# Branch B's recurrence: one piece of other TensorE work moved from between the two halves of the score products to behind them

### What does this kernel compute?

```
def _hgrn2(q, f_pre, i, lb, norm_g):
    ...
    k = (1.0 - lb) * jax.nn.sigmoid(-f_pre)
    log_f = jnp.log1p(-k)
    ...
    def step(S, inp):
        q_c, k_c, v_c, lf_c = inp
        b = jnp.cumsum(lf_c, axis=2)
        rel = jnp.where(causal, b[:, :, :, None, :] - b[:, :, None, :, :], -jnp.inf)
        scores = jnp.sum(q_c[:, :, :, None, :] * k_c[:, :, None, :, :] * jnp.exp(rel), -1)
        o = (jnp.einsum('bhts,bhsv->bhtv', scores, v_c)
             + jnp.einsum('bhtk,bhkv->bhtv', q_c * jnp.exp(b), S))
        b_end = b[:, :, -1:, :]
        S = (jnp.exp(b_end)[:, :, 0, :, None] * S
             + jnp.einsum('bhsk,bhsv->bhkv', k_c * jnp.exp(b_end - b), v_c))
        return S, o
    ...
...
    merged = sum(merge_gates[:, :, b_i] * (branches[b_i] @ w_branch[l, b_i]) for b_i in range(N_BRANCH))
```

### Which lines change?

The piece between the two halves is taken out, and the call behind the scores issues five pieces in place of four. The number and the order of the pieces stay; the signal `s_b_scores_done` stays on the last score product.

```diff
                 for j in range(2):
-                    if j == 1:
-                        fill(1)
                     for l in range(NLOW):
                         for nb in range(4):
                             for hh, r in enumerate(halves):
...
                 last.then_inc(s_b_scores_done, 1)
-                fill(4)
+                fill(5)
                 pe.wait_ge(s_b_p_ready, 10 * i + 10)
```

### Where does the old version spend its time?

How to read it: one execution, slowest core, us unless ns; L and a number is a source line. 1 busy time by engine, 2 the same in 40 slices (tenths; PEclk the granted TensorE clock), 3 DMA queues, 4 the chain that set the end, 5 groups by cost and what they waited for, 6 DMA issues and landing times.

```text
span 1106.6 us, 23043 instructions
## 1 busy us (share of the span) xinstructions
PE 1075.6 (97%) x9992; PEld 830.4 (75%) x9992; DVE 595.6 (54%) x1068; ACT 319.9 (29%) x533; POOL 375.6 (34%) x343
## 2 busy tenths in 40 slices
PE   7999999999999999999999999999999999999997
PEld 5686787767677777777777786877878777887885
DVE  3768933986555332343443118647778587423543
ACT  4545113321521221221221033144545341001221
POOL 1431533312356312212212233244434239762000
PEclk9999999999999999999999999999999999999999
DMA  9700111200100101101111021120101126412221
GB/s 352 259 20 9 48 50 47 76 29 24 40 26 26 49 25 35 40 25 36 37 29 31 28 68 33 44 58 26 50 25 37 39 68 242 143 39 95 95 76 58
DMA packets 80133, 70.28 MB, mean 64 GB/s; under 512 B 4128, under 2 KB 68896, under 8 KB 80032
## 3 DMA queue, kind: packets, MB, share of 16 engines
q1 hardware_dynamic: 74560, 49.34, 14.3%
q10 hardware_dynamic: 5472, 19.47, 4.8%
HBM read 64.60 MB, written 4.19 MB: 62 GB/s over the span
## 4 chain that ended last, share of the span: by engine, by line
PE 88%; DVE 7%; POOL 2%; DMA 1%; ACT 1%; issue 1%; SPq 1%; DVEq 0%; ACTq 0%; POOLq 0%
PE bank L591 53%; PE bank L1104 8%; PE bank L640 8%; PE bank L692 2%; PE bank L1059 1%; DVE slots L1678 1%; PE bank L919 1%; PE bank L915 1%; DMA slots<-in_w_mod 1%; PE bank L797 1%; PE bank L861 1%; PE bank L884 1%; DVE slots L1662 1%; PE bank L972 1%; POOL y_lo L477 1%
## 5 line engine op out<-in xcount | busy, mean ns | idle before, releaser
L591 PE MATMUL bank<-hn_hi,w_hi 128*128 128x512 f32 x880 | 363.0, 412 | 5.8 <-ACT slots L1216 2.3
L591 PE MATMUL bank<-hn_lo,w_hi 128*128 128x512 f32 x880 | 344.4, 391 | 0.0
L591 PE MATMUL bank<-hn_hi,w_lo 128*128 128x512 f32 x880 | 343.8, 391 | 0.0
L506 POOL CAST w_hi<-w_raw 128x512 fp32r<-128x512 f32 x110 | 87.0, 791 | 556.6 <-PE bank L591 556.6
L591 PEld LDWEIGHTS bank<-hn_hi,w_hi 128*128 128x128 f32 x880 | 165.3, 188 | 47.7 <-issue 6.9
L591 PEld LDWEIGHTS bank<-hn_hi,w_lo 128*128 128x128 f32 x880 | 165.6, 188 | 36.4
L591 PEld LDWEIGHTS bank<-hn_lo,w_hi 128*128 128x128 f32 x880 | 165.8, 188 | 32.0 <-issue 1.9
L508 POOL TENSOR_TENSOR w_lo<-w_raw,w_hi 128x512 fp32r<-128x512 f32 x110 | 156.2, 1420 | 8.8
L1238 ACT ACTIVATE stage<-bank 128x512 f32<-128x512 f32 x64 | 37.2, 598 | 160.8 <-PE bank L591 141.9
L1216 ACT ACTIVATE slots<-bank 128x512 f32<-128x512 f32 x42 | 24.6, 598 | 123.0 <-PE bank L591 123.0
L1837 DVE TENSOR_TENSOR stage<-stage,bank 128x512 f32<-128x512 f32 x48 | 33.0, 687 | 49.8 <-PE bank L640 48.6
(11 more groups left out here) (329 smaller groups left out, 1604.9 us busy)
## 6 DMA issues: line engine op xcount, KB each, us to landing
w_raw<-in_w_in SPq DMA_DIRECT2D x110, 256.0 KB, 2.8
slots<-in_w_mod SPq DMA_DIRECT2D x16, 512.0 KB, 11.4
slots<-in_x SPq DMA_DIRECT2D x8, 512.0 KB, 9.6
w_branch<-in_w_branch SPq DMA_DIRECT2D x32, 128.0 KB, 2.6
slots<-in_w_mod ACTq DMA_DIRECT2D x8, 512.0 KB, 5.4
slots<-in_w_out ACTq DMA_DIRECT2D x8, 512.0 KB, 6.3
xr<-in_x ACTq DMA_DIRECT2D x8, 512.0 KB, 3.5
out<-xr ACTq DMA_DIRECT2D x8, 512.0 KB, 2.6
```

The source lines that it names most:

```text
L506: nc.gpsimd.tensor_copy(w_hi[p][:, :, :], w_raw[p][:, :, :]).then_inc(s_pool_step, 1)
L591: last = mm(o, w[p][:, k4, :], h[:, k, n * HALF:(n + 1) * HALF], start=(p == 0 and k4 == 0 and q == 0), stop=(p == 1 and k4 == 3 and q == 2))
```

### What were the times without the change?

| what | value |
|---|---|
| runs, median | 1107.57 us |
| profiled execution, span | 1106.6 us |
| PE busy | 1075.6 us, 97% of the span, 9992 products |
| PEld busy (weight loads) | 830.4 us, 9992 loads |
| granted TensorE clock | 9 tenths or more in all 40 slices |
| chain that ended last | PE 88%, DVE 7%, issue 1% |
| instruction queue q8 | 79 packets, 1.29 MB, 0.5% of 16 engines' span |
| the recurrence of B | about 742 to 885 us |
| products of line 1059 | 1536, first at 743.5 us, last at 880.2 us |

### What was predicted before the run?

The prediction took TensorE, busy 97% of the span, to bound the kernel. Longer gaps of 6.4 us less 1.6 us saved made 4.8 us slower, forecast as 1112.2 us, range 1106.0 to 1115.0 us.

### Did it help?

New time over old: 1.0064, so slower.

The changed kernel took 1115.54 us (median of 6 runs, 1111.41 to 1116.65) where the kernel before took 1107.44 us (6 runs, 1106.29 to 1109.70). The ratio is 1.0064, with a 95% interval from 1.0052 to 1.0076: slower (the two medians alone give 1.0073). The runs of the changed kernel spread widely, and their mean granted clocks go with it: 0.995 in the two of 1111.41 and 1112.52 us, 0.992 or 0.993 in the four from 1115.17 to 1116.65 us.

What follows compares the result with a forecast made beforehand.

Steps and rivals of the forecast that it cites:

- The mechanism: In the score products of branch B, four 3.6 us-total gaps were read as TensorE's instruction stream, arriving in packets, falling behind.
- The growth of the gaps: In four of eight blocks, removing the middle piece lengthens each gap by about 1.60 us, 6.4 us in all.
- The saving: Between score halves, one change-over to large products and one back go, an estimated 0.2 us in each of 8 blocks, 1.6 us.
- the sum: For the whole kernel, gap growth less the change-over saving: 6.4 - 1.6 = 4.8 us slower.
- earlier scores would buy nothing: In the recurrence, scores done 1.6 us sooner gain nothing, since TensorE doesn't wait for their sums.

### Why was the prediction right, and where its sizes were off?

The main cause: the piece between the halves covered the arrival of TensorE's next instruction packet. Without it the four gaps in the score products grew from 3.6 to 10.6 us, and behind three of them TensorE ran for a while at 1.2 GHz, which cost another 4.4 us.

- **The mechanism was right.** The prediction read the four idle stretches of 0.8 to 1.0 us, which nothing in the profile released, as the instruction stream falling behind. Shown by moving the packet borders alone: 128 more entries in TensorE's stream ahead of everything sent the four gaps from the second, fourth, fifth and seventh block to the first, third, sixth and eighth, at 2.3 to 2.8 us each. If TensorE's entries in a trace are numbered in order of start, each of the 16 gaps in four traces ends at an entry that leaves 193 when divided by 256, and an instruction packet starts 2.4 to 3.0 us before each gap ends.
- The Trainium skill (Runtime: NRT & Kernel Launch, Instruction fetch mechanics) says that the stream is refilled in blocks of 16 KiB, 256 instructions, the next one fetched while the current one runs, and that the cost of a border is mostly hidden. The traces agree on the block (16,384 bytes, multiples of 256) and differ on the cost: up to 2.83 us stood open here.
- **The growth of the gaps was nearly right in size.** Forecast were 4 x 1.60 = 6.4 us, measured 7.1 us. With half a piece left between the halves the gaps summed to 6.4 us, with two pieces to nothing (one wait of 0.16 us just behind the scores was left), so the covering works by the length of the work. The delay behind it hardly varies: in the four traces with gaps it is 3.6 to 4.2 us from the entry 256 before to the one that ends the gap, with none, half or all of the piece in between. The packet's transfer itself takes 0.9 to 1.5 us, and TensorE goes on 1.2 to 1.6 us after its end; what fills that time no run shows.
- **The saving was too small.** For the change-overs between large and small products 0.2 us a block was put in; a block without a gap got 0.39 us shorter. Of this 0.15 us is the burst itself, which now runs on (1.64 us in place of 0.84 + 0.95), and the rest lies in the large products. In eight blocks that is 3.1 us and not 1.6.
- **What the sum left out is the clock.** It took the time after a gap to be what it was before. But the granted clock fell to 0.50 to 0.54 in the first 2 us behind three of the gaps, and the same 30 products took 8.27 to 8.65 us in place of 7.04. With the growth of 7.1, the clock's 4.4 and the saving of 3.1 us the sum is 8.4 us, against 1115.54 - 1107.44 = 8.1 us between the medians. Without the clock it is 4.0 us: the forecast of 4.8 us lacked this term above all, and its errors in growth and saving, 0.7 and 1.5 us, partly cancel. The clock's term is that of one profiled execution; the six runs lie between 1111.41 and 1116.65 us, the slower ones at a lower mean granted clock. In the kernel before the term wasn't to be seen: behind its gaps, none over 0.97 us, the clock stayed at 1.00.
- **The forecast and its range.** The way and the order of size were right, but the median of 1115.54 us lies 0.5 us above the upper end of the range, 1106.0 to 1115.0 us. The forecast of 1112.2 us is also not quite its own sum: 1107.57 + 4.8 is 1112.4.
- **That earlier scores would buy nothing was right**: between the blocks' scores and their ends TensorE waited for no other engine, before or after; only the gaps stood on its path.

What stays open is when exactly the clock falls. With half a piece between the halves it fell behind gaps of 1.61 and 1.83 us and stayed up behind 1.39 and 1.58; in the changed kernel it stayed up behind one of 2.81 us.

### What carries over to other kernels?

A long run of tiny products with a weight load each can outrun TensorE's own instruction stream; idle time released by nothing, in only some of a loop's equal rounds, is the sign to look for. Large products placed inside such a run were worth more here than the same products behind it, because they use few instructions while the next packet arrives: from none over one piece to two between the halves the kernel went from 1115.5 over 1107.4 to 1104.0 us. When a change lengthens an idle stretch of TensorE, the granted clock behind it belongs in the sum.

### What did the runs show of the hardware that was not expected?

- The clock can fall to 1.2 GHz behind a gap of 1.61 us, as it did with half a piece between the halves. The products behind that gap then took 1.43 us longer, so the loss was nearly as large as the gap.
- Which rounds of a loop stand is set by how many instructions lie ahead of them in the program: 128 entries more at the start of the kernel moved every gap to another block of a recurrence that begins some 740 us later.
- A border between two packets, which comes at every 256th entry, does not make a gap by itself. In the changed kernel the third and the eighth block (from 781.65 and 883.41 us) also run across two borders, with the first only 12 and 34 entries into the block, and they have none. In these two the last instruction packet ahead of the second border starts at 778.62 and 882.24 us, while the large products before the block still run. In the second block, which has a gap, it starts only at 761.85 us, 1.7 us after the block's first border (760.13 us).
